# Attention value products in three split passes over 256 queries, three steps behind their last block

**Profile.** How to read it: one execution, slowest core, us unless ns; L and a number is a source line. 1 busy time by engine, 2 the same in 40 slices (tenths; PEclk the granted TensorE clock), 3 DMA queues, 4 the chain that set the end, 5 groups by cost and what they waited for, 6 DMA issues and landing times.

```text
span 1630.7 us, 23690 instructions
## 1 busy us (share of the span) xinstructions
PE 1596.3 (98%) x9384; PEld 1547.0 (95%) x9384; DVE 1042.4 (64%) x1620; ACT 662.5 (41%) x1068; POOL 81.1 (5%) x50
## 2 busy tenths in 40 slices
PE   6999899999999999999999999999999999999998
PEld 5999889999999999999999888799999999999998
DVE  5433665786775577478554666678677747846764
ACT  4532224553343244144432666555424414423431
POOL 3000200000000000000122222000000000000000
PEclk9999999999999999999999999999999999999999
DMA  4122002122222122212223211031232221221232
GB/s 139 52 58 60 27 14 78 52 78 63 67 78 78 52 78 78 78 52 72 79 67 85 65 44 39 12 91 53 65 91 54 83 71 53 71 85 52 78 88 68
DMA packets 197293, 108.11 MB, mean 66 GB/s; under 512 B 5536, under 2 KB 195104, under 8 KB 197184
## 3 DMA queue, kind: packets, MB, share of 16 engines
q1 hardware_dynamic: 195520, 104.61, 22.8%
q0 software_dynamic: 288, 1.57, 0.3%
q10 hardware_dynamic: 1376, 0.42, 0.1%
HBM read 99.51 MB, written 3.15 MB: 63 GB/s over the span
## 4 chain that ended last, share of the span: by engine, by line
PE 88%; DVE 7%; ACT 2%; issue 2%; DMA 1%; ACTq 0%; DVEq 0%
PE unit_ps L574 13%; PE unit_ps L576 13%; PE unit_ps L575 13%; PE unit_ps L875 12%; PE unit_ps L876 12%; PE unit_ps L877 12%; PE unit_ps L1042 2%; PE misc_ps L1009 1%; PE misc_ps L574 1%; PE misc_ps L576 1%; PE misc_ps L575 1%; PE unit_ps L769 1%; DVE w_lo L1495 1%; DVE h_pair L1752 1%; PE misc_ps L741 1%
## 5 line engine op out<-in xcount | busy, mean ns | idle before, releaser
L875 PE MATMUL unit_ps<-h_pair,w_hi 128*128 128x384 f32 x1232 | 412.7, 335 | 4.0 <-ACT t L1374 3.0
L877 PE MATMUL unit_ps<-h_pair,w_lo 128*128 128x384 f32 x1232 | 411.6, 334 | 0.0
L876 PE MATMUL unit_ps<-h_pair,w_hi 128*128 128x384 f32 x1232 | 411.5, 334 | 0.0
L574 PE MATMUL unit_ps<-pair_b,w_hi 128*128 128x384 f32 x960 | 322.8, 336 | 5.2 <-DVE w_lo L1495 3.1
L576 PE MATMUL unit_ps<-pair_b,w_lo 128*128 128x384 f32 x960 | 320.9, 334 | 0.0
L575 PE MATMUL unit_ps<-pair_b,w_hi 128*128 128x384 f32 x960 | 320.9, 334 | 0.0
L875 PEld LDWEIGHTS unit_ps<-h_pair,w_hi 128*128 128x128 f32 x1232 | 231.3, 188 | 6.1 <-ACT t L1374 3.6
L876 PEld LDWEIGHTS unit_ps<-h_pair,w_hi 128*128 128x128 f32 x1232 | 231.3, 188 | 0.0
L877 PEld LDWEIGHTS unit_ps<-h_pair,w_lo 128*128 128x128 f32 x1232 | 231.3, 188 | 0.0
L574 PEld LDWEIGHTS unit_ps<-pair_b,w_hi 128*128 128x128 f32 x960 | 180.3, 188 | 7.5 <-DVE w_lo L1495 4.4
L575 PEld LDWEIGHTS unit_ps<-pair_b,w_hi 128*128 128x128 f32 x960 | 180.3, 188 | 0.4
(11 more groups left out here) (256 smaller groups left out, 2051.5 us busy)
## 6 DMA issues: line engine op xcount, KB each, us to landing
w_raw<-in_w_gate SPq DMA_DIRECT2D x22, 512.0 KB, 3.9
w_raw<-in_w_up SPq DMA_DIRECT2D x22, 512.0 KB, 5.2
w_raw_more<-in_w_gate SPq DMA_DIRECT2D x22, 512.0 KB, 4.0
w_raw_more<-in_w_up SPq DMA_DIRECT2D x22, 512.0 KB, 5.2
w_raw<-in_w_down SPq DMA_DIRECT2D x24, 384.0 KB, 3.6
w_raw_more<-in_w_down SPq DMA_DIRECT2D x24, 384.0 KB, 3.5
w_raw<-in_ab_w_in SPq DMA_DIRECT2D x16, 512.0 KB, 3.9
w_raw<-in_c_w_in SPq DMA_DIRECT2D x12, 512.0 KB, 3.7
```

What stands on the lines that cost most here:

```text
L574: pe.matmul(out, w_hi, m_hi, start=start, stop=False)
L875: pe.matmul(out, hi, m_hi, start=starts and k == 0, stop=False, skip_group_check=True)
L876: pe.matmul(out, hi, m_lo, start=False, stop=False, skip_group_check=True)
L877: last = pe.matmul(out, lo, m_hi, start=False, stop=k == HK - 1, skip_group_check=True)
```

**Timings so far.**

| | before |
|---|---|
| median of 3 runs | 1629.88 us (1629.03 to 1631.87) |
| profiled execution, its own time | 1632.63 us |
| span of the profile | 1630.7 us |
| TensorE (PE) busy | 1596.3 us, 98% |
| VectorE (DVE) busy | 1042.4 us, 64% |
| ScalarE (ACT) busy | 662.5 us, 41% |
| GpSimd (POOL) busy | 81.1 us, 5% |
| chain that ended last, by engine | PE 88%, DVE 7%, ACT 2%, issue 2%, DMA 1% |

**Reference program.**

```python
def c_mixer(x, norm_g, w_in, qn_g, kn_g, w_out):
    h = rms_norm(x, norm_g)
    q, k, v = jnp.split(h @ w_in, [...], axis=-1)
    q = rms_norm(q.reshape(b_, s_, ATTN_HEADS, HEAD_DIM), qn_g)
    k = rms_norm(k.reshape(b_, s_, KV_HEADS, HEAD_DIM), kn_g)
    ...
    q = apply_axial_rope(q, ang_row, ang_col)
    k = apply_axial_rope(k, ang_row, ang_col)
    ...
    def block(qblk):
        sc = jnp.einsum('bqkgd,bskd->bkgqs', qblk, k).astype(jnp.float32) * scale
        pr = jax.nn.softmax(sc, axis=-1).astype(v.dtype)
        return jnp.einsum('bkgqs,bskd->bqkgd', pr, v)

    o = lax.map(block, qb)
    ...
    return x + o @ w_out
```

**Patch.** A prompt head is now two items of 256 queries, with the sample's item of 256 queries between them. The value product becomes `product3` on split values and split probabilities. So the flip has two readers: ScalarE writes the high part, VectorE one slot later the low part. The values of each key/value head are split once. An item's product is planned one slot later than before (but for the last). The reciprocal that VectorE takes of a head's root comes one slot later.

```diff
-    for _s, _len in ((0, SEQ), (SEQ, DEC)):
-        for _q in range(_len // P):
-            STEPS.append((len(ITEMS), _h, _s, _len, _q))
-        ITEMS.append((_h, _s, _len))
+    for _s, _len, _q in ((0, SEQ, 0), (SEQ, DEC, 0), (0, SEQ, 2)):
+        STEPS += [(len(ITEMS), _h, _s, _len, _q), (len(ITEMS), _h, _s, _len, _q + 1)]
+        ITEMS.append((_h, _s, _len, _s + _q * P))
         LAST_STEP.append(len(STEPS) - 1)
...
             _put(_at + 11 + _r + LAG, "flip", _t)
+            _put(_at + 12 + _r + LAG, "flip_low", _t)
             if _t in LAST_STEP:
-                _put(_at + 13 + _r + LAG, "values", LAST_STEP.index(_t))
-                _put(_at + 14 + _r + LAG, "result", LAST_STEP.index(_t))
+                _wait = 1 if _t < len(STEPS) - 1 else 0
+                _put(_at + 13 + _wait + _r + LAG, "values", LAST_STEP.index(_t))
+                _put(_at + 14 + _wait + _r + LAG, "result", LAST_STEP.index(_t))
...
     _put(_at + 2, "sums", _i)
+    _put(_at + (3 if _kind == "q" else 2), "scale", _i)
...
                 if j >= 2:
-                    pe.wait_ge(pT_read, j - 1)
+                    pe.wait_ge(pT_lo, j - 1)
...
             def values(a):
-                h, s0, ln = ITEMS[a]
-                kv = h // (AH // KVH)
-                pe.wait_ge(pT_read, LAST_STEP[a] + 1)
+                h, s0, ln, _ = ITEMS[a]
+                kv, sample = h // (AH // KVH), int(s0 > 0)
+                pe.wait_ge(v_split, kv + 1)
+                pe.wait_ge(pT_lo, LAST_STEP[a] + 1)
                 if a:
                     pe.wait_ge(pv_lo, a)
                 for m in range(ln // P):
-                    last = pe.matmul(values_bank[:, 0:ln], v_c[:, s0 // P + m, kv * HD:(kv + 1) * HD],
-                                     probsT[a % 2][:, m, 0:ln], start=m == 0, stop=m == ln // P - 1)
+                    last = product3(values_bank[:, 0:QW], v_hi[kv][:, s0 // P + m, :], v_lo[kv][:, s0 // P + m, :],
+                                    probs_hi[sample][:, m, :], probs_lo[sample][:, m, :], m == 0, m == ln // P - 1)
                 last.then_inc(pv_done, 1)
...
+            def flipped_lo(j):
+
+                a, _, _, ln, qt = STEPS[j]
+                part, sample = slice(qt % 2 * P, (qt % 2 + 1) * P), int(ln == DEC)
+                dve.wait_ge(pT_hi, j + 1)
+                dve.tensor_tensor(probs_lo[sample][:, 0:ln // P, part], flip_bank(j)[:, 0:ln].rearrange("p (m q) -> p m q", q=P),
+                                  probs_hi[sample][:, 0:ln // P, part].bitcast(F32), ALU.subtract).then_inc(pT_lo, 1)
...
                 for what, i in PLAN.get(slot, ()):
-                    if what == "sums":
+                    if what == "scale":
                         head_inverse(i)
```

More of the change, by code:

```diff
@@ L186 @@
 for _h in range(AH):
-    for _s, _len in ((0, SEQ), (SEQ, DEC)):
-        for _q in range(_len // P):
-            STEPS.append((len(ITEMS), _h, _s, _len, _q))
-        ITEMS.append((_h, _s, _len))
+    for _s, _len, _q in ((0, SEQ, 0), (SEQ, DEC, 0), (0, SEQ, 2)):
+        STEPS += [(len(ITEMS), _h, _s, _len, _q), (len(ITEMS), _h, _s, _len, _q + 1)]
+        ITEMS.append((_h, _s, _len, _s + _q * P))
         LAST_STEP.append(len(STEPS) - 1)
-HEAD_STEPS = len(STEPS) // AH
+HEAD_STEPS, HEAD_ITEMS = len(STEPS) // AH, len(ITEMS) // AH
 PLAN = {}
@@ L225 @@
     if _kind == "q":
+        if _j == AH // KVH - 1:
+            _put(_at + 11 + HEAD_STEPS, "values_high", 1)
+            _put(_at + 13 + HEAD_STEPS, "values_low", 1)
         for _r in range(HEAD_STEPS):
@@ L295, in trunk_kernel @@
         expsum = at("expsum", [2, 2], fresh(32))
+        sample_lo_at = fresh(2 * 2 * P * 4)
         assert place[0] <= nc.sbuf_usable_end, (place[0], nc.sbuf_usable_end)
@@ L330, in trunk_kernel @@
         kpair = at("kpair", [KVH, 2, TOK], Dreg, F32R)
-        v_c = at("v_c", [TT, KVH * HD], Dreg + 4 * KB3)
+        v_turned = at("v_turned", [TT, HD], Dreg + 5 * KB3)
+        v_hi = [at("v0_hi", [TT, HD], Dreg + 4 * KB3, F32R), at("v1_hi", [TT, HD], Dreg, F32R)]
+        v_lo = [at("v0_lo", [TT, HD], B + 14 * KB3, F32R), at("v1_lo", [TT, HD], Dreg + KB3, F32R)]
         v_flat = [T[5], sumsq]
@@ L335, in trunk_kernel @@
         probs = [probs[0][:, 0:SEQ], probs[1][:, 0:SEQ], probs[2][:, :, :].rearrange("p a b -> p (a b)")]
-        probsT = [at("probs_t", [4, SEQ], Dreg + 8 * KB3),
-                  at("sample_t", [7, TOK], T_AT[5])[:, 0:7:6, SEQ:TOK]]
+        QW = 2 * P
+        probs_hi = [at("probs_hi", [4, QW], Dreg + 8 * KB3, F32R),
+                    at("sample_hi", [7, TOK], T_AT[5], F32R)[:, 0:7:6, SEQ:TOK]]
+        probs_lo = [at("probs_lo", [4, QW], Dreg + 8 * KB3 + 4 * QW * 4, F32R),
+                    at("sample_lo", [2, QW], sample_lo_at, F32R)]
         raw_more = at("w_raw_more", [2, KT, P], B + 2 * max(CHUNKS) * KB3)
@@ L433, in trunk_kernel @@
                                                       sem("s_inv"), sem("s_norm"))
-        pT_done, pT_read, pv_done, pv_hi, pv_lo = (sem("pT_done"), sem("pT_read"), sem("pv_done"), sem("pv_hi"),
-                                                   sem("pv_lo"))
+        pT_done, pT_hi, pT_lo, pv_done, pv_hi, pv_lo = (sem("pT_done"), sem("pT_hi"), sem("pT_lo"), sem("pv_done"),
+                                                        sem("pv_hi"), sem("pv_lo"))
+        v_halved, v_split = sem("v_halved"), sem("v_split")
         input_passed = sem("input_passed")
@@ L1061, in between @@
                             pe.wait_ge(vT_read, HEADS + i)
+                            pe.wait_ge(v_split, i)
                         for m in range(TT):
@@ L1080, in _ @@
                         if kind == "o":
-                            pe.wait_ge(pv_lo, 2 * (k + 1))
+                            pe.wait_ge(pv_lo, HEAD_ITEMS * (k + 1))
                         if j == 0:
@@ L1437, in flipped, with values_halved @@
                 act.wait_ge(pT_done, j + 1)
[L1438 to L1441, removed]
+                earlier = a - (1, 3, 2)[a % HEAD_ITEMS]
+                if earlier >= 0:
+                    act.wait_ge(pv_done, earlier + 1)
+                act.activation(probs_hi[int(ln == DEC)][:, 0:ln // P, qt % 2 * P:(qt % 2 + 1) * P],
+                               flip_bank(j)[:, 0:ln].rearrange("p (m q) -> p m q", q=P), ACT.Copy).then_inc(pT_hi, 1)
+            def values_halved():
+                act.wait_ge(s_done, AH // KVH * HEAD_STEPS)
+                act.activation(v_hi[1][:, :, :], v_turned[:, :, :], ACT.Copy).then_inc(v_halved, 1)
             def result_hi(a):
-                h, s0, ln = ITEMS[a]
+                h, _, _, q0 = ITEMS[a]
                 act.wait_ge(pv_done, a + 1)
-                act.activation(pairB[:, h, 0, s0:s0 + ln], values_bank[:, 0:ln], ACT.Copy).then_inc(pv_hi, 1)
+                act.activation(pairB[:, h, 0, q0:q0 + QW], values_bank[:, 0:QW], ACT.Copy).then_inc(pv_hi, 1)
             def gained_ropes(kind, turn):
@@ L1476, in _ @@
                     elif what == "values_turn":
-                        values_turned(HEADS + i + 1, unit_ps[:, 1, :, 0:HALF], v_c[:, :, i * HD:(i + 1) * HD])
+                        values_turned(HEADS + i + 1, unit_ps[:, 1, :, 0:HALF], (v_turned if i else v_hi[0])[:, :, :])
+                    elif what == "values_high":
+                        values_halved()
                 if slot - PREP_SLOT.get(slot // 8 - 1, 0) in range(8, 8 * len(C_UNITS) + 1, 8):
@@ L2004, in result_lo, with first_values_lo, second_values_lo @@
             def result_lo(a):
-                h, s0, ln = ITEMS[a]
+                h, _, _, q0 = ITEMS[a]
                 dve.wait_ge(pv_hi, a + 1)
-                dve.tensor_tensor(pairB[:, h, 1, s0:s0 + ln], values_bank[:, 0:ln],
-                                  pairB[:, h, 0, s0:s0 + ln].bitcast(F32), ALU.subtract).then_inc(pv_lo, 1)
+                dve.tensor_tensor(pairB[:, h, 1, q0:q0 + QW], values_bank[:, 0:QW],
+                                  pairB[:, h, 0, q0:q0 + QW].bitcast(F32), ALU.subtract).then_inc(pv_lo, 1)
+            def flipped_lo(j):
[4 more added lines that the diff above has]
+                                  probs_hi[sample][:, 0:ln // P, part].bitcast(F32), ALU.subtract).then_inc(pT_lo, 1)
+            def first_values_lo():
+                dve.wait_ge(vT_read, HEADS + 1)
+                dve.tensor_tensor(v_lo[0].rearrange("p (a m) e -> p a m e", a=2),
+                                  unit_ps[:, 1, :, 0:HALF].rearrange("p a (m e) -> p a m e", m=HT),
+                                  v_hi[0].rearrange("p (a m) e -> p a m e", a=2).bitcast(F32), ALU.subtract).then_inc(v_split, 1)
+            def second_values_lo():
+                dve.wait_ge(v_halved, 1)
+                dve.tensor_tensor(v_lo[1][:, :, :], v_turned[:, :, :], v_hi[1][:, :, :].bitcast(F32),
+                                  ALU.subtract).then_inc(v_split, 1)
             trunk_norm(CHAIN["c"])
@@ L2027, in _ @@
                         result_lo(i)
```

(6 more changed lines are left out.)

**Predicted.** TensorE was taken to bound the attention stage (PE busy 98%). Saving 5.5 us, less 0.8 us for added group entries, with most VectorE work hidden, gave net about -4.7 us: 1625.2 us, range 1621 to 1633 us.

**After the run.** The edit cost 1.6% of the run time.

The changed kernel takes 1656.97 us (median of 4 runs, 1654.58 to 1659.41) against 1629.45 us of the kernel before in the same set. The ratio is 1.0159, 95% interval 1.0146 to 1.0172: slower by about 26 us. The profiled execution took 1654.58 us.

A forecast was written before the change was run, and what follows sets the result against it.

The forecast's parts named there:

- TensorE's saving: Attention's value products: 30 split matmuls per head, 3.60 us in place of 4.29; 5.5 us removed over 8 heads.
- The size of the VectorE work: Attention stage: one added VectorE subtraction per step, 0.69 us for 512 columns, 0.42 us for 256; 28.8 us in all.
- I expect most of it to stay hidden: Attention stage: most of VectorE's added 28.8 us would not reach the time, with VectorE busy 64% on average.
- The rival with 11.5 us: Attention: late maxima and normalizations pass 40% of 28.8 us to flips; 11.5 us lost, about 1636.7 us; slower (over 0.2%): 0.17.
- a slot more to wait: Attention's value items: one more slot to wait for the added VectorE work, helping to hide most of its 28.8 us.

**Why the prediction was wrong.**

The main cause of the measured 26 us is a new wait of TensorE: with three value items per head, two slots apart, all in one PSUM bank, an item can't begin until VectorE has written the low part of the result before it, and VectorE is late. In the trace TensorE waits 20.0 us for it in 15 of 24 items, and after four of these waits the granted clock stands at 0.50 for some 3 us, which costs about 7 us more. With the sample's item moved to a second bank, and only the two waits added that this needs, the wait was gone, the clock was 1.00 and the kernel took 1637.52 us in place of 1656.97: the ratio to the kernel before fell from 1.0159 to 1.0032, by 20.7 us.

Point by point:

- TensorE's saving: the prediction gave a head 30 split matmuls at 0.12 us in place of 4.29 us, 5.5 us over eight heads, less an estimated 0.8 us for the entries into one more group per head. This was right. At full clock the trace has 1.43 us for a prompt item (937.37 to 938.80 us) and 0.78 us for the sample's, 3.64 us per head; times 8 the saving is 5.2 us. With the sample's item in a second bank and VectorE's subtraction at the flips left out, the kernel was 3.4 to 7.2 us faster than before (ratio 0.9967). The 0.8 us was not measured by itself. A plain float32 matmul over 512 columns took 3.43 / 4 = 0.86 us before; a split pass over 512 columns starts 0.23 us after the one before it (918.64 and 918.87 us in the changed kernel), so the plain one costs 3.7 of them. The Trainium skill, page FP8 and Floating Point Precision, section TensorE Precision Notes, says that true FP32 makes four passes through the array; the trace comes near that with 3.7.
- The size of the VectorE work: 28.8 us forecast. The trace has 0.68 us for each flip of 512 columns, so the size was right as a sum of the records. These overlap a little: with this work alone added to the kernel before, VectorE's busy time rose by 24.7 us (1042.4 to 1067.1).
- "I expect most of it to stay hidden": this step failed. The work alone, added to the kernel before, cost 11.4 us (9 to 14), about 40% of the 28.8 us; taken out of the kernel with the second bank, it gave back 10.6 us (1.0032 to 0.9967). The step leaned on an average, VectorE's busy share of 64%. In the attention itself the share was no higher than 67% (104.9 of 156 us): a busy share does not say which piece comes late.
- The rival with 11.5 us: the prediction named, as the strongest way to a slower kernel, that 40% of this work reaches TensorE's flips through late maxima and normalizations. The size came out, in part by luck, as the 40% had no working, and the way there is only in part the one named. Where the work alone was added, flips waited 6.3 us for the subtraction itself, which reads their bank. With the second bank, scores waited 5.1 us for exponentials, which wait for maxima. The time of that rival, 1636.7 us, was still 20 us short, as it lacked the next point.
- What the prediction left out: the items' wait for each other. This is the larger failure. It counted that an item's product has "a slot more to wait" for its own probabilities, and not that the product waits for the result of the item before: a term put at nothing, which measured about 20 us. Before, a prompt result was due in the slot of the rotary sum but ahead of it, and after a sample result five slots passed; the trace has 0.6 us of waits. Now the sample's result stands behind the rotary sum, and two slots after its product the next item wants the bank. With the rotary sum moved one slot later, the same work in another order, the waits of the second prompt item fell from 14.0 to 2.8 us while those of the sample's item stayed at 6.1 us, and the kernel took 1640.27 us.
- The later reciprocal does not matter: with it back at its earlier slot the kernel took 1660.25 us (ratio 1.0180, 1.0160 to 1.0199).

The sum is -5.4 us (saving), +10.6 to +12.4 us (VectorE work, with the second bank or without), +18.9 to +20.7 us (one bank; the lower figure without the VectorE work, 1.0083 to 0.9967). That it comes to 26 us is no test, as the terms are differences of the same four kernels. What bears it out is that the saving is 5.2 us by the trace too, and that the work cost 11.4 us in the kernel before. Nor are the two losses two separate mechanisms: in the changed kernel the subtraction made VectorE later, and so the bank's wait longer. Without it the waits on the result fell from 20.0 to 16.4 us, and one stretch ran at half clock in place of four: 3.6 us, and an estimated 5 us of the 7, out of the 12.4. That the work comes out at 10.6, 11.4 and 12.4 us in three kernels does not make it one mechanism.

How the 20.7 us split between the waits and the lower clock was not tested by a run of its own; the 7 us are an estimate from the granted clock, 0.96 over 181 us. It fits the kernel with the rotary sum one slot later, where the clock was 1.00: it was 17.9 us faster than the changed one, and its waits on the result were 11.1 us less. The Trainium skill, page TensorE: Matmul & The Clock Gate, section Terms, takes the penalty as the time at the lower setting times one minus its ratio; some 14 us at half clock give 7 us by it, the same reckoning.

**What to carry to other kernels.**

When a change cuts one accumulation into more and smaller ones, list for each the last reader of the bank it writes, and find where that reader stands in its engine's order: a wait that 5 slots hid can be open at 2. The extra work on an engine "busy 64%" is not free where the chain of waits already runs through it; price it at what the nearest stretch without slack would pass on. A second buffer must be another PSUM bank: the Trainium skill, page PSUM — Partial Sum Buffer, section "PSUM bank collisions raise a hardware error", says that two engines must not access one bank (in the same partitions) at once, even at different addresses; no run here shows it.

**What the runs showed of the hardware that was not expected.**

After a wait of TensorE of 2.08 us, in a stretch that was busy otherwise, its granted clock stood at 0.50 for the 3 us behind it (927 to 930 us). It did not always: behind a wait of 2.74 us, the longest, the stretch from 1044 to 1048 us has 1.00.

```profile
1044.38 0.35 PE L586 MATMUL unit_ps<-probs_hi,v_hi 128*128 128x256 f32 x1 [2.74 <-DVE pair_b L2029]
...
950.00:954.00 4.00, 3.23 (x15) 3.26 (x16) 1.73 (x6) 0.66 (x2) 0.00 (x0) 0.60 0.01 4
974.00:978.00 4.00, 3.48 (x17) 3.51 (x18) 1.48 (x6) 0.66 (x2) 0.00 (x0) 0.59 0.02 6
...
999.00:1002.00 3.00, 2.83 (x23) 2.86 (x23) 1.46 (x6) 1.34 (x4) 0.00 (x0) 1.00 0.00 0
1021.00:1025.00 4.00, 3.64 (x21) 3.67 (x22) 1.45 (x6) 1.43 (x4) 0.00 (x0) 0.69 0.00 0
1044.00:1048.00 4.00, 3.62 (x28) 3.62 (x29) 2.40 (x10) 1.94 (x5) 0.00 (x0) 1.00 0.00 0
```

Of the six waits over 2 us, the four of 2.07 and 2.08 us were followed by a stretch at half clock, those of 2.22 and 2.74 us were not. So the loss behind a wait isn't read from its length; it has to be read from the granted clock of the stretch. Why these four and not the longer two is not shown.
